# A sixth seven-product pair in the down projection of a transformer block, a new order of its products, and the gate table loaded at another place

## The edit

The down projection has six pairs for five, in three batches of two, and three pieces behind the pairs for four. The columns of pieces (`DN_CHUNK`) are reordered to suit. In all pairs but the last, the order of the seven products is M1, M2, M7, M3, M6, M5, M4, with the four of loaded pieces ahead of the three of formed blocks; the last keeps its old order. The instructions of ScalarE and VectorE are reordered to suit, and so are two of the additions behind the pairs. The second tile of the stage ahead of the gate projections gets one Silu of a single column, which loads that function's table there.

```diff
--- before.py
+++ after.py
@@ -47,12 +47,13 @@
 DN0 = FF0 + NG * WIDE_PIECES
 NPIECES = DN0 + KF
 
-DN_SPLIT = KF - 4
-DN_CHUNK = (0, 1, 2, 12, 13, 3, 14, 15, 4, 16, 17, 5, 18, 19, 6, 7, 10, 11, 8, 9, 20, 21)
-PAIRED = (3, 6, 9, 12, 16)
-LAST_PLAIN = 15
-BATCH = (2, 2, 1)
-PM_ORDER = ("M1", "M2", "M6", "M5", "M7", "M3", "M4")
+DN_SPLIT = KF - 3
+DN_CHUNK = (0, 1, 2, 12, 13, 14, 15, 3, 16, 17, 4, 18, 19, 5, 20, 21, 6, 10, 11, 7, 8, 9)
+PAIRED = (3, 5, 8, 11, 14, 17)
+LAST_PLAIN = 16
+BATCH = (2, 2, 2)
+PM_FIRST = ("M1", "M2", "M7", "M3", "M6", "M5", "M4")
+PM_LAST = ("M1", "M2", "M6", "M5", "M7", "M3", "M4")
 
 
 
@@ -145,6 +146,7 @@
 
     ident = small("ident", P)
     sgu_w = small("sgu_w", SG, P)
+    warm = small("warm", 1)
     sgub, sinkb, bias = small("sgub", SG), small("sinkb", NH), small("bias", 1)
     phalf, root = small("phalf", 1), small("root", 1)
     mhalf, eps, ones = small("mhalf", 3), small("eps", 3), small("ones", 1)
@@ -669,6 +671,8 @@
                 if t == 0:
                     split_hi(FF1 + 1)
                     x1_squares(0)
+                else:
+                    e.activation(warm[:, :], eps[:, 0:1], ACT.Silu).then_inc(table_loaded, 1)
                 h2_hi(t, 0)
                 h2_hi(t, 1)
             split_hi(FF1 + 3)
@@ -747,7 +751,6 @@
             TD_high(0)
             split_hi(DN0 + 5)
             split_hi(DN0 + 6)
-            split_hi(DN0 + 7)
             copy_turned(8)
             act_hi(8)
             copy_turned(9)
@@ -755,23 +758,27 @@
             silu(10, 0)
             silu(10, 1)
             TD_high(1)
-            split_hi(DN0 + 8)
+            split_hi(DN0 + 7)
+            copy_turned(10)
             act_hi(NG - 1)
             pair_high(1)
+            split_hi(DN0 + 8)
             split_hi(DN0 + 9)
-            split_hi(DN0 + 10)
             TD_high(2)
             pair_high(2)
+            split_hi(DN0 + 10)
             split_hi(DN0 + 11)
             split_hi(DN0 + 12)
+            TD_high(3)
             split_hi(DN0 + 13)
-            TD_high(3)
             split_hi(DN0 + 14)
             split_hi(DN0 + 15)
+            TD_high(4)
             split_hi(DN0 + 16)
             split_hi(DN0 + 17)
-            TD_high(4)
-            for d in range(18, KF):
+            split_hi(DN0 + 18)
+            TD_high(5)
+            for d in range(19, KF):
                 split_hi(DN0 + d)
             copy_pm1()
             out_squares(0, 0)
@@ -920,7 +927,7 @@
 
             def pair_sums_first(b):
                 a11, a21, a12, a22 = turned_blocks(b)
-                e.wait_ge(turned_copied, (2, 4, 4)[b])
+                e.wait_ge(turned_copied, (2, 4, 5)[b])
                 if b == 2:
                     e.wait_ge(turned_summed, 1)
                 pair_sum_of(b, 0, a21, a22, ALU.add)
@@ -1328,60 +1335,66 @@
             split_lo(DN0 + 3)
             split_lo(DN0 + 4)
             TD_low(0)
-            split_lo(DN0 + 5)
             TD1(1)
             TD3(1)
             TD2(1)
             TD4(1)
+            split_lo(DN0 + 5)
             split_lo(DN0 + 6)
-            split_lo(DN0 + 7)
             act_lo(8)
             act_lo(9)
             gated(10, 0)
             gated(10, 1)
             TD_low(1)
+            pair_sums_first(1)
+            turned_again(5)
+            pair_sums_second(1)
             act_lo(NG - 1)
-            pair_sums_first(1)
-            pair_sums_second(1)
-            split_lo(DN0 + 8)
+            split_lo(DN0 + 7)
             pair_low(1)
-            turned_again(5)
             pair_sums_first(2)
             pair_sums_second(2)
             TD1(2)
             TD3(2)
             TD2(2)
             TD4(2)
+            split_lo(DN0 + 8)
             split_lo(DN0 + 9)
+            TD_low(2)
             split_lo(DN0 + 10)
-            TD_low(2)
-            pair_low(2)
-            split_lo(DN0 + 11)
             TD1(3)
             TD3(3)
             TD2(3)
             TD4(3)
+            split_lo(DN0 + 11)
             split_lo(DN0 + 12)
+            TD_low(3)
+            pair_low(2)
             split_lo(DN0 + 13)
-            TD_low(3)
-            split_lo(DN0 + 14)
             TD1(4)
             TD3(4)
             TD2(4)
             TD4(4)
+            split_lo(DN0 + 14)
             split_lo(DN0 + 15)
+            TD_low(4)
+            TD1(5)
+            TD3(5)
+            TD2(5)
+            TD4(5)
             split_lo(DN0 + 16)
             split_lo(DN0 + 17)
-            TD_low(4)
-            for d in range(18, KF):
+            split_lo(DN0 + 18)
+            TD_low(5)
+            for d in range(19, KF):
                 split_lo(DN0 + d)
             mix(PM_BANK["M2"], PM_BANK["M2"], mix1, 2, 0)
             mix(mix2[:, :], PM_BANK["M6"], mix1, 3, 0)
             mix(mix3[:, :], PM_BANK["M5"], mix2, 4, 2)
-            mix(mix4[:, :], PM_BANK["M7"], mix2, 5, 2)
             mix(PM_BANK["M3"], PM_BANK["M3"], mix3, 6, 3)
-            mix(PM_BANK["M4"], PM_BANK["M4"], mix4, 7, 4)
-            mix(mix5[:, :], PM_BANK["M5"], mix4, 7, 4)
+            mix(mix4[:, :], PM_BANK["M7"], mix2, 6, 2)
+            mix(PM_BANK["M4"], PM_BANK["M4"], mix4, 7, 5)
+            mix(mix5[:, :], PM_BANK["M5"], mix4, 7, 5)
             mix(V56[:, 1, :], V56[:, 1, :], mix5, 7, 7)
             for t in range(TILES):
                 out_gained(t, 0)
@@ -1644,7 +1657,7 @@
                 d = PAIRED[j]
                 p, c, b, g = DN0 + d, DN_CHUNK[d], j // 2, j % 2
                 last = j == len(PAIRED) - 1
-                for m in PM_ORDER:
+                for m in PM_LAST if last else PM_FIRST:
                     if m == "M1":
                         piece_ready(p)
                         if j == 0:
@@ -1655,10 +1668,13 @@
                     elif m == "M6":
                         e.wait_ge(TD_split, j + 1)
                         e.wait_ge(pair_sums_lo, b + 1)
+                    elif m == "M7":
+                        e.wait_ge(pair_sums_lo, b + 1)
                         if j == 0:
                             e.wait_ge(act_done, 2 * NG)
                     elif m == "M5" and j == 0:
                         e.wait_ge(aT_split, NG)
+                        e.wait_ge(turned_copied, 5)
                     if m in ("M1", "M2", "M4"):
                         cc, tok = (c if m == "M1" else c + 1), chunk(1 if m == "M4" else 0)
                         a_hi, a_lo = actT_hi[:, cc, tok], actT_lo[:, cc, tok]
@@ -1777,7 +1793,7 @@
                     turn_act(NG - 1)
             for t in range(TILES):
                 for a in range(2):
-                    e.wait_ge(mixed, (1, 5, 6, 8)[2 * t + a])
+                    e.wait_ge(mixed, (1, 4, 6, 8)[2 * t + a])
                     for d in range(DN_SPLIT, KF):
                         ins = down(d, t, a)
                     ins.then_inc(dn_done, 1)
```

## The program it belongs to

```python
for l in range(DEPTH):
    h = rms_norm(x, norm_mix_pre[l])
    z = h @ w_in[l]
    ...                      # sliding-window attention and a spatial gating unit
    mix = jnp.concatenate([rms_norm(a_out, norm_out_attn[l]),
                           rms_norm(s_out, norm_out_sgu[l])], axis=-1) @ w_out[l]
    x = x + rms_norm(mix, norm_mix_post[l])
    f = (silu(h2 @ w_gate[l]) * (h2 @ w_up[l])) @ w_down[l]   # h2 = rms_norm(x, norm_ffn_pre[l])
    x = x + rms_norm(f, norm_ffn_post[l])
```

## Baseline

| what | value |
|---|---|
| time, median of 3 runs | 272.86 us (272.82 to 273.19) |
| profiled execution, its time | 272.75 us |
| profiled execution, its span on the slowest core | 270.9 us |
| busy PE / DVE / ACT / POOL | 96% / 84% / 60% / 7% |
| granted TensorE clock, mean of the slowest core | 0.994 |
| chain that ended last | PE 91%, DMA 3%, issue 2% |

### Profiler output for the unedited kernel

How to read it: one execution, slowest core, us unless ns; L and a number is a source line. 1 busy time by engine, 2 the same in 40 slices (tenths; PEclk the granted TensorE clock), 3 DMA queues, 4 the chain that set the end, 5 groups by cost and what they waited for, 6 DMA issues and landing times.

```text
span 270.9 us, 3678 instructions; the slowest of 8 cores (270.4 to 270.9 us)
## 1 busy us (share of the span) xinstructions
PE 260.9 (96%) x1349; PEld 217.3 (80%) x1349; DVE 227.8 (84%) x318; ACT 163.6 (60%) x271; POOL 18.5 (7%) x41
## 2 busy tenths in 40 slices
PE   6799999999999999999999999999999999999991
PEld 5798878888888888888888888888888888888880
DVE  1796988798997858997699998999899689999752
ACT  4786469878757776665455386566567426764021
POOL 2002000233041200000000000000000000000020
PEclk9999999999999999999999999999999999999997
DMA  6998999972547598656656678745755667810022
GB/s 156 306 315 296 326 340 296 322 239 70 145 129 184 178 243 255 187 169 190 195 156 197 189 229 235 220 157 177 200 177 166 197 196 197 196 58 0 2 79 77
DMA packets 15746, 51.79 MB, mean 191 GB/s; under 512 B 2160, under 2 KB 2288, under 8 KB 15728
## 3 DMA queue, kind: packets, MB, share of 16 engines
q1 hardware_dynamic: 15568, 51.29, 63.5%
q10 hardware_dynamic: 160, 0.26, 0.3%
HBM read 50.50 MB, written 1.05 MB: 190 GB/s over the span
## 4 chain that ended last, share of the span: by engine, by line
PE 91%; DMA 3%; issue 2%; SPq 1%; POOL 1%; DVEq 0%; ACT 0%; POOLq 0%; DVE 0%
PE S L1396 11%; PE S L1398 11%; PE S L1397 11%; PE VT L1396 10%; PE VT L1398 10%; PE VT L1397 10%; PE Z L1398 6%; PE Z L1396 6%; PE Z L1397 6%; DMA w_raw<-kv_weights 3%; PE KH L1628 1%; PE VT L1628 1%; PE VT L1491 1%; PE KH L1398 1%; PE KH L1396 1%
## 5 line engine op out<-in xcount | busy, mean ns | idle before, releaser
L475 ACT ACTIVATE w_hi<-w_raw 128x1024 fp32r<-128x1024 f32 x77 | 78.1, 1057 | 28.1 <-DVE w_raw L956 15.5
L831 DVE TENSOR_TENSOR w_lo<-w_raw,w_hi 128x1024 fp32r<-128x1024 f32 x77 | 91.2, 1217 | 3.4 <-ACT w_hi L475 3.4
L1396 PE MATMUL S<-w_hi,h2T_hi 128*128 128x512 f32 x84 | 33.3, 397 | 0.0
L1398 PE MATMUL S<-w_hi,h2T_lo 128*128 128x512 f32 x84 | 32.8, 390 | 0.0
L1397 PE MATMUL S<-w_lo,h2T_hi 128*128 128x512 f32 x84 | 32.7, 389 | 0.0
L1396 PE MATMUL VT<-w_hi,h2T_hi 128*128 128x512 f32 x68 | 26.5, 389 | 0.0
L1397 PE MATMUL VT<-w_lo,h2T_hi 128*128 128x512 f32 x68 | 26.5, 389 | 0.0
L1398 PE MATMUL VT<-w_hi,h2T_lo 128*128 128x512 f32 x68 | 26.5, 389 | 0.0
L1396 PEld LDWEIGHTS S<-w_hi,h2T_hi 128*128 128x128 f32 x84 | 15.8, 188 | 3.5 <-issue 0.3
L1398 PEld LDWEIGHTS S<-w_hi,h2T_lo 128*128 128x128 f32 x84 | 15.8, 188 | 3.4
L1397 PEld LDWEIGHTS S<-w_lo,h2T_hi 128*128 128x128 f32 x84 | 15.8, 188 | 3.1
(11 more groups left out here) (325 smaller groups left out, 601.5 us busy)
## 6 DMA issues: line engine op xcount, KB each, us to landing
w_raw<-weights SPq DMA_DIRECT2D x86, 512.0 KB, 5.1
w_raw<-kv_weights SPq DMA_DIRECT2D x4, 256.0 KB, 7.9
xtok<-x_tok SPq DMA_DIRECT2D x2, 512.0 KB, 16.3
xrest<-x_rest SPq DMA_DIRECT2D x3, 320.0 KB, 8.5
postm<-post_mix SPq DMA_DIRECT2D x1, 512.0 KB, 16.5
postf<-post_ffn SPq DMA_DIRECT2D x1, 512.0 KB, 18.7
out<-y SPq DMA_DIRECT2D x2, 256.0 KB, 2.4
xfirst<-x_first SPq DMA_DIRECT2D x1, 332.0 KB, 2.9
```

The costliest lines, as they stand in the source:

```text
L475: ins = e.activation(w_hi[s][:, :], w_raw[s][:, :], ACT.Copy)
L831: e.tensor_tensor(w_lo[s][:, :], w_raw[s][:, :], w_hi[s][:, :].bitcast(F32), ALU.subtract).then_inc(w_split, 1)
L1396: e.matmul(out_ap, lhi, rhi, start=start, stop=False, skip_group_check=onto)
L1398: return e.matmul(out_ap, llo, rhi, start=False, stop=stop, skip_group_check=onto)
```

## A guess before measuring

It took TensorE and VectorE, both running almost without a pause, as the bound. With 0.7 us saved and 1.0 to 1.1 us waited, it came to 0.35 us slower: 273.2 us, 8 in 10 between 272.5 and 273.8.

## Timing with the edit

New time over old: 1.0038, so close to no change.

Measured side by side with the kernel before: 273.90 us (median of 7, 273.37 to 275.04) against 273.14 us. The ratio is 1.0038, 95% interval 1.0026 to 1.005: the kernel became slower, by 0.7 to 1.4 us. The profiled execution took 273.37 us, its span on the slowest core (core 6) is 271.6 us.

A forecast was written before the change was run, and what follows sets the result against it.

The forecast's parts named there:

- one product saved is 0.68 us, on the path: Down projection: a sixth pair takes seven products for eight, removing 0.68 us of TensorE that waits for nothing.
- VectorE gets 6.1 us more, and ends the first mix 1.0 us after TensorE wants it: After the first pair's last product: 6.1 us added on VectorE; first mix ends at 256.9, TensorE arrives at 255.9.
- strongest way to the other side: VectorE finds 1 us, by shorter gaps or earlier third-batch sums, so the whole 0.68 us stays: 272.2 us.
- Half of the 1.0 us as a wait at piece 16, the rest at the mix: TensorE's 1.0 us wait: half at piece 16 (split at 248.9, wanted at 248.4), the rest at the first mix.
- The last stage takes 36 matmuls at the steady pace, 8.2 us: Last stage of the down projection: 36 matmuls for 48, 8.2 us for 10.9, ending at 265.1 for 264.7.
- 0.7 us saved, 1.0 to 1.1 us waited, 0.35 us slower: Sum over the down projection: TensorE's saving less its waits for VectorE, net 0.35 us slower.
- The table load was worth nothing: ScalarE ahead of the gate function: moving the 1.28 us load gains nothing, as ScalarE waits 1.41 us for TensorE behind it.
- slower by over 0.2%: Whole kernel: outcome of a time over 0.2% above the kernel before, chance 0.36.
- no change within 0.2%: Whole kernel: outcome of a time within 0.2% of the kernel before, chance 0.47.

## Afterwards

### Why the prediction had the mechanism and the sign but not the size

**The cause.** The kernel went from 273.14 to 273.90 us (ratio 1.0038, interval 1.0026 to 1.005). The sixth pair takes three matmuls, 0.68 us, from TensorE, and gives VectorE 6.0 us more to do between the end of the first pair and the additions behind the pairs (the mixes), where it had 0.56 us idle. VectorE therefore comes too late with the low part of piece 16, a weight piece that TensorE needs 8 us before the end of the pairs, and with the mixes that the last stage adds onto. TensorE loses 1.41 us: the down projection takes 57.42 us from the start of its first matmul to that of its last, for 56.69 before and 56.01 if only the product is taken off. With 1.14 us of VectorE's work left out (the low part of the third batch's sums of activations) and every matmul kept, it took 56.31 us, which is faster than before; that shows the cause.

**What the prediction said: one product saved is 0.68 us, on the path.** Right. TensorE's pace was 0.227 us a matmul in both kernels, and with VectorE relieved by 1.14 us over half of the gain came out: 56.69 to 56.31 us.

**VectorE gets 6.1 us more, and ends the first mix 1.0 us after TensorE wants it.** Right in kind and near in size: it got 6.0 us more. The first mix was to end at 256.9; it ended at 256.79 in an execution whose down projection started 0.15 us earlier, so within 0.1 us of that. The sum had taken VectorE to work without any gap. It had one of 0.16 us: ScalarE made the high part of the third batch's sums (1.04 us now, 0.61 before) just ahead of the high part of piece 10, and VectorE, which needs that, waited. The timeline of ScalarE in the changed kernel shows the order:

```profile
222.83 2.01 ACT L477 ACTIVATE w_hi<-w_raw 128x1024 fp32r<-128x1024 f32 x2 [7.07 <-DVE w_raw L963]
...
226.12 1.04 ACT L451 ACTIVATE PS_hi<-PS_raw 128x1024 fp32r<-128x1024 f32 x1
227.07 1.04 ACT L477 ACTIVATE w_hi<-w_raw 128x1024 fp32r<-128x1024 f32 x1
```

The prediction's strongest way to the other side was that VectorE gets these sums out of its way ahead of that busy part. It didn't, though there was room: the third batch's sums were formed by 219.26, VectorE then had nothing to do for 2.05 us and ScalarE nothing until 222.83, and the sums' low part (1.14 us) was made at 235.96 only. Moving it into that gap was not tried.

**Half of the 1.0 us as a wait at piece 16, the rest at the mix.** Right in place, and the wait at piece 16 was 0.65 us for 0.5 reckoned, by that same gap.

**The last stage takes 36 matmuls at the steady pace, 8.2 us; 0.7 us saved, 1.0 to 1.1 us waited, 0.35 us slower.** This is the step that failed, in its size: 1.41 us were lost and the down projection got 0.73 us slower. The prediction took TensorE to run at full pace as soon as its wait ends. It doesn't: behind each of the three points where VectorE came late or just in time (piece 16 and the first two blocks of the last stage) the next matmul came 0.32 to 0.34 us after the first, for 0.23, and a few more 0.01 us late. At the second block of the last stage the matmul is on its pace (the mix ends at 258.98, the matmul starts at 259.05) and the 0.10 us are lost all the same. The trace of the changed kernel shows where they are lost: the first weight load behind the wait starts with its own matmul (248.89 for both) and the second 0.11 us later (249.00), where in steady work the load for the next matmul starts with the running one (249.23 for both). The Trainium skill, "TensorE: Matmul & The Clock Gate", section "Step-by-step: what each phase is for", says that the engine pulls weight loads ahead of running matmuls; the trace agrees in steady work, and where the load itself was held up the lead was gone. In numbers: start of the last stage 0.1 us later than reckoned, and 0.25 us lost inside it, together about the 0.35 us by which the sum missed the down projection.

**The rest of the measured 1.04 us.** The traces explain 0.73 us, which is 0.27% and just inside the interval. What is left, 0.3 us, lies in no part behind the first 29 us: from the first matmul of the third input group to the down projection every kernel here took 178.7 to 178.9 us, on every core, and what follows the last matmul's start takes 6.5 to 6.8 us before and after. The first 29 us, where the engines wait for loads, scattered from core to core by 0.7 to 1.3 us within an execution (the third input group's first matmul came at 28.2 to 29.0 us before, at 27.8 to 28.9 us after), and in one execution, with the sixth pair and the old order of products, two cores were there 1.2 to 2.6 us late. The time is that of the slowest core, so such a start goes straight into it. The typical core agrees with the 0.7 us of the trace: over seven executions the median core of the changed kernel had a span of 271.4 us, for 270.7 us in the profiled execution of the kernel before. That the rest is this scatter is likely, but not shown. Half of the miss of 0.7 us (273.90 for 273.2) is therefore the slow restarts and the gap, and the other half stays open.

**The table load was worth nothing.** Right: with the load moved alone, in the kernel before, the down projection kept its 56.69 us and the gate projections their time; ScalarE only waited longer for TensorE behind it (2.81 us for 1.41).

**The range and the chances.** The range ended at 273.8 us, 0.1 us short, and of the three outcomes the one that came (slower by over 0.2%) had 0.36, less than no change within 0.2% (0.47). The forecast leaned on the sum of 0.35 us and left too little room for terms such as the slow restarts, which can only add.

**The order of the products was worth nothing here either**: with six pairs and the old order in all of them the down projection took 57.43 us for 57.42. About 0.3 us of the wait moved from piece 16 to an earlier formed block; VectorE's work set the end.

### What to carry to other kernels

Before trading matmuls for element-wise work, lay the second engine's queue out in time from its last idle moment, with its own durations, and compare each deadline: here 0.68 us of TensorE were bought with 6 us of VectorE, about 1 us more than it had to spare. A saving in an order or a wait that isn't the last to end moves the wait and not the end, while 1.14 us off the engine that set the end were worth 1.11 us. Count each point at which the two engines meet within 0.1 us as a cost of its own, 0.1 us here even where the matmul shows no wait.

### What was not expected of the hardware

- A late weight load costs TensorE about 0.1 us beyond the wait: 0.32 to 0.34 us from the first matmul to the second for 0.227 us. At 259.05 in the changed kernel this happens with no visible wait of the matmul at all; only its weight load shows one (0.26 us, until 259.03).
- How exact the rest is: the down projection's stretch was 56.69 or 56.70 us on all sixteen cores of two traces with five pairs, so differences of 0.1 us can be read there, while the spans of the cores of one execution differ by 0.5 to 0.9 us in the same two traces, most of it from the first 29 us.
